# Mixture-of-experts stage: weights once per expert in a ring, gated rows scatter-added in DRAM, sums copied out

## The chip, the cores and the metric

One core of one Trainium2 chip runs the whole program in one launch. The metric is device microseconds (us) of an execution, lower is better. The five engines are named as in the profile: PE (TensorE, with PEld for its weight loads), DVE (VectorE), ACT (ScalarE), POOL (GpSimd) and SP (SyncE, which here only issues transfers). Everything is fp32 unless a shape says otherwise.

## The reference

One block of a transformer with a batch of 1, 2048 tokens of width 1024 and 256 context tokens. A modulated RMS norm and an input projection feed a short convolution, a state-space scan and windowed attention, whose outputs are projected and added to the residual. All of that is the same in both kernels. What follows it is the mixture of experts, and only this is changed:

```python
scores = sigmoid(t @ router_w)                       # t: 2048 x 1024, 32 experts
_, idx = top_k(scores + router_bias, 4)
wts = sel / sum(sel) * 2.5                           # sel: the 4 picked scores
hidden = silu(t @ w_exp_gate) * (t @ w_exp_up) * gates   # 128 hidden units an expert
y = hidden @ w_exp_down
y = y + (silu(t @ w_sh_gate) * (t @ w_sh_up)) @ w_sh_down
h = h + g2 * y                                       # residual, g2 a row of 1024
```

Each token thus has 4 of 32 experts, 8192 (token, expert) pairs in all. An expert's weights are 3 x 1024 x 128 floats, 1.5 MB.

## The kernel before, in words

Up to the expert loop the program computes the residual rows `hm` (stored to `h_d` by SP, L503), their normed form (stored to `x2_d`, L505), the router's choice (DVE, L1415 to L1497) and the shared expert. The router's choice sorts the pairs by expert into slots. Every expert is padded to whole tiles of 128 slots, and NT = 95 tiles are always worked, whatever the router picks. `tok_idx` says which token row stands in each slot, `w_idx` which rows of the expert weights a tile wants, `slot_idx` and `gate_k` where the four results of each token lie and how they are weighted. `shared_in`, `tokens` and `shared_down` are PE's work of this part (L1969, L1987, L1980); ACT copies the shared expert's rows into `y` (L926).

The expert loop works on one tile per step, all engines in software pipeline, as loops over 16 turns of 6 steps:

- POOL (`fetch`, L665 on) gathers the next tile's 128 token rows from `x2_d` (`gather_x`, 512 KB, L663) and the 1.5 MB weights of a tile (`gather_w`, L668) by indirect transfers, so every one of the 95 tiles gathers a full set of weights. There are three buffers of each. The weights' buffer comes free when `down` has been done (`yd_ps`).
- PE (`experts_step`, L2046) transposes the new rows in 8 matmuls (`turn_rows`, L2022), multiplies the hidden rows of two tiles earlier by the down weights (`down`, two matmuls of 128x512, L2031), then computes gate and up of the tile before in 16 matmuls of 128x128, with the weights as the stationary operand (`gate_and_up`, L2042). Its result has the hidden units on the partitions, as `down` wants its stationary operand. An fp32 matmul that isn't a transpose stands as two records in the profile.
- ACT and DVE each scale one half of the transposed rows out of PSUM (`turned`, L935 and L1505), ACT applies silu (L943), DVE multiplies it by up (`product`) and multiplies the result rows by the row g2 into `yo` (`send`, two pieces of 128x512; both under L968).
- SP stores each `yo` tile to `pair_d` (512 KB, L530), and once a turn loads a piece of `h_d` (L527) that DVE adds to `y` (`add_base`, L1531).

After the last tile POOL waits for the stores, and then gathers for each of the 16 tiles of tokens the 4 result rows of each token (L731, 64 gathers of 512 KB); DVE adds each with its gate into `y` (L1561, 64 instructions), and SP stores `y` to the output (L539).

An engine works its instructions in order, and a wait stops all that stands behind it. Semaphores of transfers count 16 for one transfer.

Of the kernel before, what the change touches and what calls it, by code (L numbers as in the profile page):

```python
# [28 lines left out]
P = 128  # L29
# [38 lines left out]
TB = 4  # L68
# [3 lines left out]
STEPS = 6  # L72
NT = (SEQ * TOPK - NR) // P + NR
TURNS = -(-NT // STEPS)
LAST = NT - (TURNS - 1) * STEPS
assert TURNS == SEQ // P
SETS = 4
# [12 lines left out]
def block_kernel(nc, a, out):  # L90
    ctx = ExitStack()
    with ctx:
# [92 lines left out]
        w_idx = cut(49984, NT).bitcast(U32)  # L185
        tok_idx = cut(50080, NT).bitcast(U32)
        slot_idx = cut(50176, NTILE, TOPK).bitcast(U32)
        gate_k = cut(50240, NTILE, TOPK)
# [3 lines left out]
        reached = cut(0, NT, NR)  # L192
# [5 lines left out]
        wx = [cut(20992 + 3 * D * i, 3, D) for i in range(3)]  # L198
        xg = cut(30208, 3, D)
        xT = cut(33280, 2, KD, P)  # L200
        hb = cut(35328, D)
        slx = cut(16384, 2, P)
        hx = cut(16640, 2, P)
        yo = cut(42496, 3, D)
        gb = cut(20992, SETS * TOPK, D)

# [28 lines left out]
        tok_cur = [sb(f"tok_cur{i}", [P, 1], U32) for i in range(STEPS)]  # L235
        w_cur = [sb(f"w_cur{i}", [P, 1], U32) for i in range(STEPS)]
        slot_cur = [[sb(f"slot_cur{i}_{k}", [P, 1], U32) for k in range(TOPK)] for i in range(SETS)]
# [14 lines left out]
        pair_t = pair_d.rearrange("(n p) d -> n p d", p=P)  # L252
        out_t = out.rearrange("(t p) d -> t p d", p=P)
# [66 lines left out]
        reached_done = sem("reached_done")  # L320
        shg_ps, shu_ps, sh_act, prod_done = sem("shg_ps"), sem("shu_ps"), sem("sh_act"), sem("prod_done")
        shy_ps, ysh_out = sem("shy_ps"), sem("ysh_out")
        tok_cur_done, w_cur_done = sem("tok_cur_done"), sem("w_cur_done")
        xg_in = [sem(f"xg_in{i}") for i in range(3)]
        wx_in = [sem(f"wx_in{i}") for i in range(3)]
        xt_ps, xt_act, xt_dve = sem("xt_ps"), sem("xt_act"), sem("xt_dve")
        hg_ps, hu_ps, sl_out, h_done = (sem(n) for n in ("hg_ps", "hu_ps", "sl_out", "h_done"))
        yd_ps, yo_done = sem("yd_ps"), sem("yo_done")
        yo_stored = [sem(f"yo_stored{i}") for i in range(3)]
        hb_in, base_mul, base_done = sem("hb_in"), sem("base_mul"), sem("base_done")  # L330
        slot_cur_done, sum_step, out_stored = sem("slot_cur_done"), sem("sum_step"), sem("out_stored")
        gb_in = [sem(f"gb_in{i}") for i in range(SETS)]

        block = ctx.enter_context(nc.Block())

        def first(it):

            return type(it) is int and it == 0

        def tiles_in(it):  # L340
            return LAST if type(it) is int and it == TURNS - 1 else STEPS

# [52 lines left out]
        def _(sp):  # L395
# [105 lines left out]
            for pp in range(NPP):  # L501
                sp.wait_ge(hm_done, pp + 1)
                sp.dma_start(h_d[TPB * pp:TPB * (pp + 1)].rearrange("t p d -> p t d"), hm).then_inc(h_stored, 16)  # L503
                sp.wait_ge(x2_scaled, pp + 1)
                sp.dma_start(x2_d[pp * BLK:(pp + 1) * BLK, :].rearrange("(t p) d -> p t d", p=P), xo[:, pp % 2])\  # L505
# [13 lines left out]
            sp.dma_start(wsh, a["w_sh"]).then_inc(wglu_wsh_in, 16)  # L519
            sp.wait_ge(shu_ps, TB)  # L520
            sp.wait_ge(prod_done, TB)

            def serve_turn(it):

                if not first(it):
                    sp.wait_ge(base_done, it)
                sp.dma_start(hb.unsqueeze(1), h_d[bass.ds(it, 1)].rearrange("n p d -> p n d")).then_inc(hb_in, 16)  # L527
                for s in range(tiles_in(it)):
                    sp.wait_ge(yo_done, it * (2 * STEPS) + 2 * (s + 1))
                    sp.dma_start(pair_t[bass.ds(it * STEPS + s, 1)].rearrange("n p d -> p n d"),  # L530
                                 yo[:, s % 3].unsqueeze(1)).then_inc(yo_stored[s % 3], 16)

            serve_turn(0)
            with sp.Fori(1, TURNS - 1) as it:
                serve_turn(it)
            serve_turn(TURNS - 1)
            with sp.Fori(0, NTILE) as t:
                sp.wait_ge(sum_step, t * TOPK + TOPK)
                sp.dma_start(out_t[bass.ds(t, 1)].rearrange("n p d -> p n d"), y[:, bass.ds(t, 1), :])\  # L539
                    .then_inc(out_stored, 16)  # L540
            sp.wait_ge(out_stored, 16 * NTILE)

        @block.gpsimd
        def _(pool):
# [91 lines left out]

            pool.wait_ge(cst_in, 48)
# [17 lines left out]
            def take_tok(it, s):  # L655
                pool.tensor_copy(tok_cur[s % STEPS][:, :], tok_idx[:, bass.ds(it * STEPS + s, 1)]).then_inc(tok_cur_done, 1)

            def take_w(it, s):
                pool.tensor_copy(w_cur[s % STEPS][:, :], w_idx[:, bass.ds(it * STEPS + s, 1)]).then_inc(w_cur_done, 1)  # L659

            def gather_x(it, s):

                pool.indirect_dma_start(xg[:, s % 3], None, x2_d,  # L663
                                        bass.IndirectOffsetOnAxis(ap=tok_cur[s % STEPS][:, :], axis=0)).then_inc(xg_in[s % 3], 16)

            def gather_w(s):
                i = s % 3
                pool.indirect_dma_start(wx[i].rearrange("p a b -> p (a b)"), None, a["w_exp"],  # L668
                                        bass.IndirectOffsetOnAxis(ap=w_cur[s % STEPS][:, :], axis=0)).then_inc(wx_in[i], 16)

            def fetch(it, s):

                n = it * STEPS + s
                static = type(n) is int
                if not (static and n + 1 >= NT):
                    pool.wait_ge(tok_cur_done, n + 2)
                    if not (static and n < 2):
                        pool.wait_ge(xt_ps, it * (2 * STEPS) + 2 * (s - 1))
                    if not (static and n + 2 >= NT):
                        take_tok(it, s + 2)  # L680
                    else:
                        pool.tensor_copy(tok_cur[(s + 2) % STEPS][:, :], tok_idx[:, 0:1]).then_inc(tok_cur_done, 1)
                    gather_x(it, s + 1)
                if not (static and n < 3):
                    pool.wait_ge(w_cur_done, n + 1)
                    pool.wait_ge(yd_ps, it * (2 * STEPS) + 2 * (s - 2))
                    if not (static and n + 1 >= NT):
                        take_w(it, s + 1)
                    else:
                        pool.tensor_copy(w_cur[(s + 1) % STEPS][:, :], w_idx[:, 0:1]).then_inc(w_cur_done, 1)  # L690
                    gather_w(s)

            def fetch_turn(it):
                for s in range(tiles_in(it)):
                    fetch(it, s)
# [1459 lines left out]
```

## Time and profile before

| What | Value |
|---|---|
| Median of 3 runs | 2115.12 us (2113.86 to 2115.47) |
| The profiled execution's own time | 2112.36 us |
| Its span, first to last instruction | 2110.6 us |
| Busy shares of the span | PE 88%, DVE 51%, POOL 27%, ACT 25% |
| Granted TensorE clock, mean | 0.942 |
| Moved by DMA | 402 MB, of it HBM read 313.5 MB, written 87.3 MB |

The profile is of one execution. "Granted clock" is the share of full speed that TensorE was given. A line number is one of the kernel printed above. Transfers are listed at their issuing engine, with the time from issue to landing, that is until the last of the 16 counts is in.

### The profile page before, as it was taken

Reading aid. Unit: us, or ns where it says so; the run is one execution under the profiler, and the core shown is the slowest. Engines: PE = TensorE matmul, PEld = TensorE weight load, DVE = VectorE, ACT = ScalarE, POOL = GpSimd, SP = SyncE. Lnnn points to the kernel's source line nnn. Section 1 sums busy time; section 2 is a strip of 40 time slices with the busy share of each in tenths; the row PEclk is TensorE's granted clock in tenths of the full one; section 3 lists DMA queues with packets and bytes.
Section 4 is the critical chain, followed back from the end, with each engine's and each line's share of the span. In section 5 each row is a group of like instructions: output and inputs, shape, how many; then the busy total and the mean of one; then the engine's idle time right before and its main releaser. Section 6 shows DMA issues by size and latency. Waiting matters only on the chain.

```text
span 2110.6 us, 29523 instructions
## 1 busy us (share of the span) xinstructions
PE 1852.1 (88%) x10889; PEld 1299.5 (62%) x10890; DVE 1073.1 (51%) x1980; ACT 534.3 (25%) x1274; POOL 560.1 (27%) x831
## 2 busy tenths in 40 slices
PE   6489999999979999989999999999999999999400
PEld 1367777677756666656455554578777778888300
DVE  8943443333257788963212125655445454554476
ACT  1101111110025566641112121422222222222100
POOL 5600000000024556530000000233333333333385
PEclk9599999999989999999999989999999999999855
DMA  8531101100052320031223130499999999999798
GB/s 306 200 82 28 28 28 28 28 8 8 6 186 100 137 66 18 25 117 65 84 76 120 60 137 3 150 371 418 417 418 408 411 419 424 426 425 423 280 367 320
DMA packets 115864, 402.04 MB, mean 190 GB/s; under 512 B 26688, under 2 KB 40000, under 8 KB 102976
## 3 DMA queue, kind: packets, MB, share of 16 engines
q0 software_dynamic: 39152, 241.98, 28.7%
q1 hardware_dynamic: 72400, 156.76, 20.2%
q10 hardware_dynamic: 4224, 2.10, 0.3%
q8 instruction: 59, 0.97, 0.2%
q14 instruction: 29, 0.24, 0.0%
HBM read 313.50 MB, written 87.29 MB: 190 GB/s over the span
## 4 chain that ended last, share of the span: by engine, by line
PE 72%; DMA 11%; DVE 9%; POOL 3%; issue 3%; ACT 2%; POOLq 0%; DVEq 0%; SPq 0%; ACTq 0%
PE banks L2042 11%; PE banks L1919 11%; PE banks L1615 11%; DMA arena<-in_w_exp,w_cur 9%; PE banks L2031 5%; PE banks L1704 5%; DVE arena L968 4%; PE banks L1792 3%; PE banks L1805 3%; PE banks L1711 3%; PE banks L1969 3%; PE banks L2022 3%; POOL arena L731 2%; PE banks L1943 2%; DVE arena L1140 1%
## 5 line engine op out<-in xcount | busy, mean ns | idle before, releaser
L2042 PEld LDWEIGHTS banks<-arena 128*128 128x128 f32 x3040 | 350.2, 192 | 76.5 <-issue 41.4
L2042 PE MATMUL banks<-arena 128*128 128x128 f32 x3040 | 358.2, 276 | 17.2 <-DMA arena<-in_w_exp,w_cur 16.0
L968 DVE TENSOR_TENSOR arena<-banks,arena 128x512 f32<-128x512 f32 (+1 forms) x243 | 153.9, 664 | 290.3 <-PE banks L1919 181.0
L968 DVE TENSOR_TENSOR arena<-arena 128x256 f32<-128x256 f32 (+13 forms) x415 | 292.2, 731 | 14.7 <-PE banks L1987 3.9
L1615 PE MATMUL banks<-arena 128*128 128x256 f32 x1056 | 236.4, 385 | 2.3 <-DVE arena L1140 2.3
L1919 PE MATMUL banks<-arena 128*128 128x512 f32 x512 | 230.9, 607 | 0.0
L1615 PEld LDWEIGHTS banks<-arena 128*128 128x128 f32 x1056 | 203.1, 193 | 31.4 <-DVE arena L1140 3.0
L935 ACT ACTIVATE arena<-banks,mod,scale 128x128 f32<-128x128 f32 x380 | 142.8, 456 | 182.8 <-PE banks L2022 182.8
L2031 PE MATMUL banks<-arena 128*128 128x512 f32 x380 | 179.1, 594 | 0.9 <-DVE arena L968 0.9
L1919 PEld LDWEIGHTS banks<-arena 128*128 128x128 f32 x512 | 97.7, 195 | 113.9 <-issue 113.9
L968 DVE TENSOR_TENSOR arena<-arena,banks 128x128 f32<-128x128 f32 (+1 forms) x111 | 29.8, 269 | 262.9 <-issue 214.1
L1505 DVE TENSOR_SCALAR arena<-banks,scale,mod 128x128 f32<-128x128 f32 x380 | 129.6, 403 | 49.3 <-PE banks L2022 49.1
L590 POOL DMA_DIRECT2D arena<-drvT_d x16 | 9.3, 583 | 522.2 <-PE banks L1659 522.2
L632 POOL TENSOR_SCALAR arena<-arena,rden 128x640 f32<-128x640 f32 (+1 forms) x128 | 98.5, 785 | 138.8 <-DVE rden L1306 138.8
L1704 PE MATMUL banks<-arena 128*128 128x512 f32 x256 | 112.5, 592 | 0.0
L1315 DVE TENSOR_REDUCE mx<-banks 128x2 f32<-128x1280 f32 (+1 forms) x64 | 93.2, 1456 | 35.9 <-PE banks L1778 35.1
L832 ACT ACTIVATE arena<-banks,negm 128x640 f32<-128x640 f32 (+1 forms) x128 | 99.5, 778 | 43.7 <-DVE negm L1318 43.7
L845 ACT ACTIVATE arena<-banks 128x512 f32<-128x512 f32 x140 | 83.7, 598 | 95.6 <-PE banks L1792 85.5
L668 POOL DMA_INDIRECT arena<-in_w_exp,w_cur x95 | 94.3, 992 | 50.4 <-issue 49.3
L1792 PE MATMUL banks<-ident,arena 128*128 128x128 f32 x624 | 98.2, 280 | 9.4 <-ACT arena L845 7.7
L1561 DVE SCALAR_TENSOR_TENSOR arena<-arena 128x1024 f32 x64 | 82.5, 1289 | 44.1 <-DMA arena<-pair_d,slot_cur 36.9
L659 POOL COPY w_cur<-arena 128x1 uint32 (+1 forms) x95 | 18.0, 190 | 313.5 <-PE banks L2031 313.2
(241 smaller groups left out, 2474.8 us busy)
## 6 DMA issues: line engine op xcount, KB each, us to landing
pair_d<-arena SPq DMA_DIRECT2D x95, 512.0 KB, 8.0
arena<-in_w_mod SPq DMA_DIRECT2D x12, 2048.0 KB, 8.1
arena<-in_x SPq DMA_DIRECT2D x16, 1024.0 KB, 5.7
h_d<-arena SPq DMA_DIRECT2D x8, 1024.0 KB, 5.3
x_d<-arena SPq DMA_DIRECT2D x8, 1024.0 KB, 4.0
arena<-h_d SPq DMA_DIRECT2D x16, 512.0 KB, 10.5
out<-arena SPq DMA_DIRECT2D x16, 512.0 KB, 6.2
arena<-in_w_in SPq DMA_DIRECT2D x2, 3072.0 KB, 15.8
```

Source lines behind the costliest of these rows:

```text
L632: ins = pool.tensor_scalar(p, p, rden[:, g % 2, j:j + 1], 1.0, ALU.mult, ALU.mult)
L668: pool.indirect_dma_start(wx[i].rearrange("p a b -> p (a b)"), None, a["w_exp"], bass.IndirectOffsetOnAxis(ap=w_cur[s % STEPS][:, :], axis ...
L832: act.activation(Pb[g % 3][:, h, 0:n], lines[:, at:at + n], ACT.Exp, bias=negm[:, g % 2, h:h + 1], scale=SCALE, accum_out=rs[:, g % 2, h:h ...
L935: ins = act.activation(xT[:, s % 2, k], PS[0][:, k * P:(k + 1) * P], ACT.Identity, scale=scale2[:, k:k + 1], bias=mod2[:, k:k + 1])
L968: return dve.tensor_tensor(o, x, z, op)
L1505: ins = dve.tensor_scalar(xT[:, s % 2, 4 + k], PS[1][:, k * P:(k + 1) * P], scale2[:, 4 + k:5 + k], mod2[:, 4 + k:5 + k], ALU.mult, ALU.add)
L1615: mm = pe.matmul(bank, w_in[:, k, col:col + P], xnT[:, b % 2, k], start=(k == 0), stop=(k == KD - 1))
L1704: mm = pe.matmul(PS[5][:, :], xnT[:, b % 2, k, t * P:(t + 1) * P], w_in[:, k, COL_Q:COL_Q + 512], start=(k == 0), stop=(k == KD - 1))
L1792: mm = pe.transpose(PS[6][:, h * P:(h + 1) * P], Pb[g % 3][:, 2 * ab + kv, at:at + P], ident[:, :])
L1919: mm = pe.matmul(PS[r], mixT[:, k, (TPB * pp + t) * P:(TPB * pp + t + 1) * P], w_out[:, k, half], start=(k == 0), stop=(k == KD - 1))
L2031: pe.matmul(PS[2 + h], hx[:, s % 2], wx[s % 3][:, 2, h * 512:(h + 1) * 512], start=True, stop=True)\
L2042: mm = pe.matmul(PS[4 + 2 * m + s % 2][:, 0:P], wx[s % 3][:, m, k * EF:(k + 1) * EF], xT[:, s % 2, k], start=(k == 0), stop=(k == KD - 1))
```

## The change

It touches the mixture of experts alone. Weights: SP loads each expert's 1.5 MB once, in the order of the experts, into a ring of 4 places, and tells PE over `w_ready`; PE reads from SBUF into registers which expert a tile wants and where in the ring it stands. The rows of `x2_d` get 32 more columns with the token's gates, so that a gather brings them along; POOL picks the tile's expert's column. Gate and up are now one product of 8 matmuls of 128x256 with the tokens as the stationary operand, after which PE transposes the hidden rows and ACT copies them back (`turn_h`, `turned_h`). DVE's `send` multiplies by the gate and by g2. POOL scatters the 128 rows into `acc_d` with an accumulating transfer, one at a time, since tiles can name the same row. `acc_d` begins as the residual rows (in the place of `h_d`); the shared expert's rows, with g2 multiplied into its down weights, are added to it by four accumulating transfers of 2 MB. Slots without a token get rows of their own past the 2048. At the end SP and ACT each copy half of `acc_d` to the output. All loops over tiles are unrolled.

```diff
-STEPS = 6
+RING = 4
+ROWS = SEQ + P
+XW = D + NR
+HOLD = 8
...
-        h_d = nc.dram_tensor("h_d", [NTILE, P, D], F32).ap()
-        x2_d = nc.dram_tensor("x2_d", [SEQ, D], F32).ap()
-        pair_d = nc.dram_tensor("pair_d", [NT * P, D], F32).ap()
+        x2_d = nc.dram_tensor("x2_d", [ROWS, XW], F32).ap()
+        acc_d = nc.dram_tensor("acc_d", [ROWS, D], F32).ap()
...
+            sp.wait_ge(gates_done, 1)
+            sp.dma_start(x2_d[0:SEQ, D:XW].rearrange("(t p) r -> p t r", p=P), rt[5]).then_inc(rows_ready, 16)
+            def load_expert(e):
+                sp.dma_start(ring[:, (e % RING) * 3 * D:(e % RING + 1) * 3 * D], a["w_exp"][e * P:(e + 1) * P, :])\
+                    .then_inc(ring_in[e % RING], 16)
+            def announce(e):
+                sp.wait_ge(ring_in[e % RING], 16 * (e // RING + 1))
+                sp.sem_inc(w_ready, 1)
+            sp.wait_ge(shg_ps, TB)
             sp.wait_ge(shu_ps, TB)
             sp.wait_ge(prod_done, TB)
-            def serve_turn(it):
...
+            for e in range(RING):
+                load_expert(e)
+            for e in range(RING - 1):
+                announce(e)
+            sp.wait_ge(idx_done, 1)
+            for e in range(NR - RING):
+                announce(e + RING - 1)
+                last = sp.value_load(used_w[0:1, e:e + 1], min_val=2, max_val=2 * NT)
+                sp.wait_ge(yd_ps, last)
+                load_expert(e + RING)
+            announce(NR - 1)
+            sp.wait_ge(scattered, 16 * NT)
+            sp.dma_start(out[0:SEQ // 2, :], acc_d[0:SEQ // 2, :]).then_inc(out_stored, 16)
+            sp.wait_ge(out_stored, 32)
...
+            pool.memset(zero, 0.0).then_inc(zero_done, 1)
...
+            pool.wait_ge(wglu_wsh_in, 32)
+            pool.tensor_tensor(wsh[:, 2], wsh[:, 2], g2bc, ALU.mult).then_inc(shared_scaled, 1)
...
+            def add_shared(b):
+                pool.wait_ge(ysh_out, 8 * (b + 1))
+                pool.dma_start(acc_d[b * TW:(b + 1) * TW, :].rearrange("(t p) d -> p t d", p=P), y[:, 4 * b:4 * b + 4],
+                               accum_op=ALU.add).then_inc(shared_added, 16)
+            pool.wait_ge(h_stored, 16 * NPP)
+            for b in range(TB - 1):
+                add_shared(b)
...
+            def take_tok(n):
+                link(pool.tensor_copy(tok_cur[n % 4][:, :], tok_idx[:, n:n + 1]))
+            def gather(n):
+                if n >= 3:
+                    pool.wait_ge(xt_ps, 2 * (n - 2))
+                    pool.wait_ge(gate_done, n - 2)
+                pool.indirect_dma_start(xg[:, n % 3], None, x2_d,
+                                        bass.IndirectOffsetOnAxis(ap=tok_cur[n % 4][:, :], axis=0)).then_inc(xg_in[n % 3], 16)
+            def take_gate(n):
+                e = pool.value_load(exp_col[0:1, n:n + 1], min_val=0, max_val=NR - 1)
+                pool.wait_ge(xg_in[n % 3], 16 * (n // 3 + 1))
+                if n >= 4:
+                    pool.wait_ge(yo_done, 2 * (n - 3))
+                pool.tensor_copy(gate[:, n % 4:n % 4 + 1], xg[:, n % 3, bass.ds(e + D, 1)]).then_inc(gate_done, 1)
+            def scatter(n):
+                pool.wait_ge(yo_done, 2 * (n + 1))
+                if n >= 1:
+                    pool.wait_ge(scattered, 16 * n)
+                link(pool.tensor_copy(row_cur[n % 2][:, :], tok_idx[:, n:n + 1]))
+                pool.indirect_dma_start(acc_d, bass.IndirectOffsetOnAxis(ap=row_cur[n % 2][:, :], axis=0), yo[:, n % HOLD],
+                                        None, compute_op=ALU.add).then_inc(scattered, 16)
...
+            for n in range(2):
+                take_tok(n)
+            gather(0)
+            add_shared(TB - 1)
+            for n in range(NT + 3):
+                if n + 2 < NT:
+                    take_tok(n + 2)
+                if n + 1 < NT:
+                    gather(n + 1)
+                if n < NT:
+                    take_gate(n)
+                if n == 3:
+                    pool.wait_ge(shared_added, 16 * TB)
+                if n >= 3:
+                    scatter(n - 3)
...
+            def turned_h(n):
+                act.wait_ge(ht_ps, n + 1)
...
+                act.activation(hT[:, n % 2], PS[6 + n % 2][:, 0:P], ACT.Copy).then_inc(ht_out, 1)
...
+                    dve.scalar_tensor_tensor(out=yo[:, n % HOLD, half], in0=PS[2 + h], scalar=gate[:, n % 4:n % 4 + 1],
+                                             in1=g2bc[:, half], op0=ALU.mult, op1=ALU.mult).then_inc(yo_done, 1)
...
+            def turn_h(n):
+                pe.wait_ge(h_done, n + 1)
...
+                pe.transpose(PS[6 + n % 2][:, 0:P], hx[:, n % 2], ident[:, :]).then_inc(ht_ps, 1)
+            def place(n):
+                return pe.value_load(ring_at[0:1, n:n + 1], min_val=0, max_val=(RING - 1) * 3 * D)
+            def gate_and_up(n):
+                need = pe.value_load(need_w[0:1, n:n + 1], min_val=1, max_val=NR)
+                at = place(n)
+                pe.wait_ge(w_ready, need)
...
+                for k in range(KD):
+                    w = ring[:, bass.ds(at + k * EF, 2 * D)].rearrange("p (m c) -> p m c", c=D)[:, :, 0:EF]
+                    mm = pe.matmul(PS[4 + n % 2][:, 0:2 * EF], xT[:, n % 2, k], w, start=(k == 0), stop=(k == KD - 1))
+                mm.then_inc(gu_ps, 1)
+            def down(n):
+                at = place(n)
+                pe.wait_ge(ht_out, n + 1)
...
+                    pe.matmul(PS[2 + h], hT[:, n % 2], ring[:, bass.ds(at + 2 * D + h * 512, 512)], start=True, stop=True)\
+                        .then_inc(yd_ps, 1)
+            for n in range(NT + 2):
+                if n < NT:
+                    turn_rows(n)
+                if 0 <= n - 2:
+                    turn_h(n - 2)
+                if 0 <= n - 1 < NT:
+                    gate_and_up(n - 1)
+                if 0 <= n - 2:
+                    down(n - 2)
```

ACT also zeroes the 128 spare rows of `x2_d` and `acc_d` in five transfers ahead of its `statistics(0)`. DVE no longer computes `gate_k` and `slot_idx` (L1462, L1465, L1471), and after the first `oh_t` piece it computes the tables that the registers read (`expert_tables`) in the place of `w_idx`: the same comparison and sum (L1484, L1487), then ten small instructions. The last lines of the loop in which DVE summed `y`, POOL gathered `pair_d` and SP stored `y` are removed.

## Rows read from the trace of the kernel before

**Rows 1.** Stretches: start:end, us; busy us (count) by engine, PEclk, DMA share, GB/s
```profile
1300.00:1364.00 64.00, 62.62 (x224) 30.77 (x223) 48.42 (x52) 21.64 (x37) 15.82 (x17) 1.00 0.27 104
1364.00:1981.00 617.00, 596.66 (x4180) 490.39 (x4179) 307.27 (x697) 169.14 (x475) 211.66 (x368) 1.00 0.99 406
1981.00:2110.60 129.60, 0.00 (x0) 0.00 (x0) 82.51 (x64) 0.00 (x0) 92.22 (x128) 0.51 0.89 328
```

**Rows 2.** Timeline of one step of the expert loop: start, us, engine, line, what
```profile
1604.47 1.04 PE L2022 MATMUL banks<-ident,arena 128*128 128x128 f32 x8
...
1605.34 1.88 PE L2031 MATMUL banks<-arena 128*128 128x512 f32 x4
...
1607.06 3.73 PE L2042 MATMUL banks<-arena 128*128 128x128 f32 x32
1607.46 0.18 POOL L659 COPY w_cur<-arena 128x1 uint32 x1 [3.64 <-PE banks L2031]
1608.17 0.96 POOL L668 DMA_INDIRECT arena<-in_w_exp,w_cur  x1 [0.53 <-issue]
...
1610.63 1.04 PE L2022 MATMUL banks<-ident,arena 128*128 128x128 f32 x8
...
1611.27 1.50 ACT L935 ACTIVATE arena<-banks,mod,scale 128x128 f32<-128x128 f32 x4 [1.95 <-PE banks L2022]
```

**Rows 3.** What PE and POOL waited for, 1364 to 1981: us, times, longest
```profile
PE banks L2042 <- DMA arena<-in_w_exp,w_cur: 16.0, 24, 1.5
...
POOL w_cur L659 <- PE banks L2031: 313.2, 91, 4.9
```

**Rows 4.** Transfers issued from 1400 to 1950: total, then KB each, median us to landing
```profile
DMA packets 38779, 230.53 MB, mean 419 GB/s; under 512 B 4314, under 2 KB 4314, under 8 KB 27873
...
pair_d<-arena SPq DMA_DIRECT2D x85, 512.0 KB, 8.1
...
arena<-in_w_exp,w_cur POOLq DMA_INDIRECT x86, 11.6
arena<-x_d,tok_cur POOLq DMA_INDIRECT x85, 12.4
```

**Rows 5.** Timeline of the input projection: fp32 matmuls of 256 columns
```profile
512.56 7.17 PE L1615 MATMUL banks<-arena 128*128 128x256 f32 x32
```

**Rows 6.** Gathers of 512 KB issued from 1340 to 1372, median us to landing
```profile
arena<-x_d,tok_cur POOLq DMA_INDIRECT x5, 5.0
```

**Rows 7.** A load and a store of 1 MB issued from 700 to 1100
```profile
arena<-in_x SPq DMA_DIRECT2D x4, 1024.0 KB, 4.9
...
x_d<-arena SPq DMA_DIRECT2D x3, 1024.0 KB, 4.0
```

**Rows 8.** Timeline of the loop's opening
```profile
1356.94 0.21 DVE L1497 CAST arena<-arena 128x95 uint32<-128x95 f32 x1
...
1357.67 0.96 POOL L663 DMA_INDIRECT arena<-x_d,tok_cur  x1 [0.15 <-POOL tok_cur L656]
...
1363.81 1.09 PE L2022 MATMUL banks<-ident,arena 128*128 128x128 f32 x8 [0.69 <-ACT arena L926]
...
1366.15 1.06 PE L2022 MATMUL banks<-ident,arena 128*128 128x128 f32 x8 [1.25 <-ACT arena L935]
...
1371.61 0.70 PE L2031 MATMUL banks<-arena 128*128 128x512 f32 x1
```

**Rows 9.** Timeline of the router's end: PE's shared expert, DVE's index work
```profile
1339.60 7.06 PE L1980 MATMUL banks<-arena 128*128 128x512 f32 x16
1339.79 5.72 DVE L968 TENSOR_TENSOR arena<-arena 128x2048 bf16<-128x2048 f32 x3 [1.84 <-PE banks L1987]
```

**Rows 10.** Timeline of the loop's end and of the last addition
```profile
1979.25 1.48 DVE L968 TENSOR_TENSOR arena<-banks,arena 128x512 f32<-128x512 f32 x2 [1.29 <-PE banks L2031]
...
2101.79 5.57 DVE L1561 SCALAR_TENSOR_TENSOR arena<-arena 128x1024 f32 x4 [0.66 <-DMA arena<-pair_d,slot_cur]
```

**Rows 11.** Stretch 1250 to 1275, columns as in the first group
```profile
1250.00:1275.00 25.00, 21.35 (x96) 16.59 (x95) 8.82 (x25) 10.74 (x21) 0.44 (x2) 0.66 0.45 168
```

More of the change, by code:

```diff
@@ L197, in block_kernel @@
         y = cut(0, NTILE, D)
[L198 to L201, printed above, removed]
+        ring = cut(20992, RING * 3 * D)
+        xg = cut(33280, 3, XW)
+        xT = cut(36448, 2, KD, P)
+        yo = cut(38496, HOLD, D)
         slx = cut(16384, 2, P)
         hx = cut(16640, 2, P)
-        yo = cut(42496, 3, D)
-        gb = cut(20992, SETS * TOPK, D)
+        hT = cut(16896, 2, P)
+        gate = cut(17152, 4)
+        zero = cut(20480, 512)
         ident = sb("ident", [P, P])
@@ L1496, in _ @@
                                           op0=ALU.mult, op1=ALU.add))
-            dve.tensor_copy(tok_idx, tok_f[:, 0:NT]).then_inc(idx_done, 1)
-            def turned(it, s):
-                dve.wait_ge(xt_ps, it * (2 * STEPS) + 2 * (s + 1))
-                if not (first(it) and s < 2):
-                    dve.wait_ge(hu_ps, it * STEPS + (s - 1))
+            link(dve.tensor_scalar(pad, tok_f[:, 0:NT], 0.0, pad_row, ALU.is_equal, ALU.mult))
+            dve.scalar_tensor_tensor(out=tok_idx, in0=tok_f[:, 0:NT], scalar=-1.0, in1=pad, op0=ALU.add,
+                                     op1=ALU.add).then_inc(idx_done, 1)
@@ L1507, in turned, with product, send @@
                 ins.then_inc(xt_dve, 1)
-            def send(it, s):
-                if not (first(it) and s < 3):
-                    dve.wait_ge(yo_stored[s % 3], it * 32 + 16 * (s // 3))
+            def product(n):
+                dve.wait_ge(sl_out, n + 1)
+                if n >= 2:
+                    dve.wait_ge(ht_ps, n - 1)
+                tt(hx[:, n % 2], slx[:, n % 2], PS[4 + n % 2][:, EF:2 * EF], ALU.mult).then_inc(h_done, 1)
+            def send(n):
+                dve.wait_ge(gate_done, n + 1)
+                if n >= HOLD:
+                    dve.wait_ge(scattered, 16 * (n - HOLD + 1))
@@ L1524, in experts_step @@
-            def experts_step(it, s):
-                turned(it, s)
-                if not (first(it) and s < 2):
-                    send(it, s - 2)
-                if not (first(it) and s < 1):
-                    product(it, s - 1)
-            def add_base(it):
-                base = y[:, bass.ds(it, 1), :]
-                tt(base, base, g2bc.unsqueeze(1), ALU.mult).then_inc(base_mul, 1)
-                dve.wait_ge(base_mul, it + 1)
-                dve.wait_ge(hb_in, it * 16 + 16)
-                tt(base, base, hb.unsqueeze(1), ALU.add).then_inc(base_done, 1)
@@ L1539, in experts_turn @@
-            def experts_turn(it):
-                for s in range(tiles_in(it)):
-                    experts_step(it, s)
-                    if s == 3:
-                        add_base(it)
-            dve.wait_ge(ysh_out, 2 * NTILE)
-            experts_turn(0)
-            with dve.Fori(1, TURNS - 1) as it:
-                experts_turn(it)
-            experts_turn(TURNS - 1)
-            send(TURNS - 1, LAST - 2)
-            product(TURNS - 1, LAST - 1)
-            send(TURNS - 1, LAST - 1)
@@ new lines, in send @@
+                    dve.scalar_tensor_tensor(out=yo[:, n % HOLD, half], in0=PS[2 + h], scalar=gate[:, n % 4:n % 4 + 1],
+                                             in1=g2bc[:, half], op0=ALU.mult, op1=ALU.mult).then_inc(yo_done, 1)
+            dve.wait_ge(ysh_out, 2 * NTILE)
+            dve.wait_ge(rows_ready, 96)
+            for n in range(NT + 2):
+                if n < NT:
+                    turned(n)
+                if 0 <= n - 1 < NT:
+                    product(n - 1)
+                if 0 <= n - 2:
+                    send(n - 2)
@@ L2046, in experts_step @@
-            def experts_step(it, s):
-                turn_rows(it, s)
-                if not (first(it) and s < 2):
-                    down(it, s - 2)
-                if not (first(it) and s < 1):
-                    gate_and_up(it, s - 1)
             pe.wait_ge(ysh_out, 2 * NTILE)
             pe.wait_ge(idx_done, 1)
-            for s in range(STEPS):
-                experts_step(0, s)
-            with pe.Fori(1, TURNS - 1) as it:
-                for s in range(STEPS):
-                    experts_step(it, s)
```

301 lines of the change are left out of this document (99 added, 202 removed).

## The prediction

> **What bounds the kernel now.** I read the stretches first [rows 1]. Up to 1364 us PE is busy nearly all the time and DMA is not (share 0.27). From 1364 to 1981, the expert loop, both are full: PE is busy 596.7 of 617 us and the DMA share is 0.99 at 406 GB/s. From 1981 to the end PE does nothing; POOL gathers, DVE adds and DMA is at 0.89. So there are three parts to price: the opening, 95 steps, and a tail of 129.6 us.
>
> The timeline of one step says what PE needs of it [rows 2]: from one L2022 to the next it is 6.16 us, made of 0.87 for the eight transposes, 1.72 for `down` and 3.57 for gate and up (differences of the starts). 95 such steps are 585 us; from the first transposes to the last `send` it took 616.9 [rows 8, 10], or 6.49 a step. Of the 32 us between them, 16.0 are PE's waits for weights [rows 3]. POOL is not a limit: it waited 313.2 us for PE before it fetched weights. The transfers show the second limit [rows 4]: 230.53 MB in 550 us is 419 GB/s, and 2.7 MB a step at that rate is 6.4 us. Gathers that land in 5.0 us when little else moves [rows 6] take 12.4 here. So PE and DMA limit the loop together, and taking DMA's load away alone gives back about 30 us at most. The rest of the gain can only be in the tail, and the danger is any new wait above 6.2 us a step.
>
> **PE's step.** The eight transposes (0.87) and `down` (1.72) stay. Gate and up become 16 records of 256 columns: 32 of them took 7.17 us with the last one's tail, 0.22 each [rows 5], so 3.5 us. The transpose of the hidden rows adds 0.87 / 8 = 0.11. The sum is 6.2 us. Its copy by ACT (near 0.3 us, behind the 1.50 of `turned` [rows 2]) must be in before `down`, which stands behind 3.5 us of gate and up, so it is hidden; with PE late for any reason that cover only grows. DVE does less than before, as `add_base` goes. DMA carries, a step, 0.54 MB of rows, 0.53 MB of weights (1.57 MB x 32 / 95) and a scatter that reads 0.52 MB twice and writes it, 1.05 MB if both reads count: 2.1 MB, or 5.1 us at 419 GB/s, no longer a limit by its bytes.
>
> **The scatter chain.** This is what I expect to set the step. `scatter(n)` waits on POOL until `scatter(n - 1)` has landed, and behind it stand the next gather and the next gate. Between two scatters POOL also does a register load, three small copies and a gather (0.96 us [rows 2]), some 3.5 us in all, inside the landing time. So the step is P = landing + restart. No row shows an accumulating transfer. Nearest is the gather of 512 KB, 5.0 us [rows 6]; a store lands 0.9 us sooner than a load of the same 1 MB [rows 7]; the second read of 0.52 MB costs 1.25 us at 419 GB/s [rows 4]. That gives 5.35 us alone. The weights now come on SP's queue beside it: 1.26 us of transfer a step, half of it in the scatter's way, 0.6 us. The restart is the index copy, 0.18, with a gap of 0.15 to 0.53 before the transfer [rows 8, 2] and the wake-up, 0.6 in all. P = 6.6 us. From below, landing in 5.35 with a restart of 0.35 is 5.7, less than PE's 6.2, so P is 6.2 then. From above, a 512 KB store in today's loop took 8.1 us [rows 4], P = 8.7; the furthest row, today's gather at 12.4, would give 13, which I leave outside the range, since it belongs to DMA at 1.01 of its share. I take 6.6, near the quiet row, since DMA would be busy 5.1 of 6.6 us.
>
> The Trainium skill ("DMA: Bandwidth & Descriptors", Anatomy of one DMA) has a POOL-issued transfer take about 2.0 us plus bytes over 436 GB/s. By that rule a scatter of 512 KB with two reads would land in 4.4 us, the chain would never be late, and PE would set the step (the first rival). The trace is against it: the quiet gathers took 5.0 us where the rule has 3.2.
>
> **The opening.** Before, `idx_done` came at 1357.15, the first gather went at 1357.67, PE turned tile 0 at 1363.81 and tile 1 at 1366.15 [rows 8]. PE's second group of shared rows starts at 1339.60 [rows 9] and the fourth is out 0.7 us before tile 0's transposes [rows 8], so a group takes 8.2 us and the third is out at about 1355.5. Then the third of the shared expert's accumulating transfers (2 MB) goes, and the fourth at 1363.8, ahead of tile 1's gather on the same queue. Each moves 4.2 MB by the count above, 10 us. So tile 0 comes at about 1368 and tile 1 at about 1379, 13 us later than before. `down(0)` stood at 1371.61 [rows 8]; it moves by 13 and by 3.6, since gate and up of tile 1 now stand ahead of it, and the `send` behind it ends at 1390. That is when the first scatter can go. If the second read is free it is 1380; at half this speed 1410. A drop of TensorE's clock in these waits, as between 1250 and 1275 at 0.66 granted [rows 11], would cost some 5 us of it, hidden if the scatters are the limit.
>
> Costed at nothing: DVE's index work loses eight instructions and gains about ten smaller ones; its cover is PE's shared expert, 7.06 us of L1980 and a wait for DVE's 5.72 and one short instruction [rows 9]. The pieces that PE waits for there are the same in both kernels; the new tables stand after the first and are covered unless they end later than PE's first group (then by the difference, at most 2 us). The gates' store, the product of the shared weights with g2 on POOL, and the zeroed rows lie beside PE's 62.6 of 64 us before 1364 [rows 1] or earlier; the five transfers on ACT stand ahead of `statistics(0)`, which waits for a whole projection. Uncovered they would be 5 us together. The ring's loads run three experts ahead.
>
> **The tail.** Before: 131 us from the last `send` starting at 1979.25 to the end [rows 10]. Now: the last scatter's landing, then 8.4 MB copied from DRAM to DRAM, which no row shows. At 419 GB/s it is 20 us; if the engines read and write in turn, 40. I take 30 between them, as nothing speaks for either end, and 2.5 for start and landing.
>
> **The sum.** The span is 1390 + 95 P + 32 = 1422 + 95 P. With P = 6.6 it is 2049 us, against 2110.6. The profiled execution's own time was 2112.36, 1.8 above its span, and the median is 2.8 above that; I add both, and predict 2054 us. Equal to before is P = 7.25, only 0.65 us of a transfer's landing away.
>
> **Rivals.**
> - *PE sets the step.* The scatter lands in under 5.6 us, P = 6.2: 2011, told as 2016. For it: 5.35 alone. Against: weights beside it and the restart. Chance 0.20.
> - *The scatter chain is slow.* An accumulating transfer must fetch a row of DRAM, add and write it, and if these don't overlap it lands like today's stores, at 8.1: P = 8.7, span 2249, told as 2253. The place is POOL's wait for the scatter before; it decides against the change from P = 7.25, that is a landing over 6.65 us. For it: two reads, and rows to DRAM that are strewn. Against: DMA has room now. Chance 0.30.
> - *Registers hold PE.* PE reads three registers from SBUF in each step, and ten of its matmuls take their address from one. The nearest row is POOL's gap ahead of a transfer, 0.53 us in the loop with registers against 0.15 outside it [rows 2, 8]: 0.38 x 3 over 6.2 is P = 7.3, told as 2122; nothing, if PE's queue still holds work. Chance 0.12, as the read is asked for with `down` and eight transposes still to run. The Trainium skill ("DMA: Bandwidth & Descriptors", Latency and other measured facts) has about 600 ns as the floor of a `tensor_load`; three of them in the open would make P = 8.0 and 2187 us.
> - *Near the old time*, P of 7.1 to 7.4 by the parts above. Chance 0.06.
> - That it doesn't do what it says: 32 loads instead of 95 are written out in the program, so no chance is kept; but the bytes saved are no gain beyond 30 us, as PE needs its 6.2.
>
> **How the numbers follow.** The forecast (P from 6.35 to 7.1, 2030 to 2101) has 0.32, PE's case 0.20, the slow chain 0.30, registers 0.12, and near the old time 0.06, of which 0.04 within 0.2% (4 us, what a measurement of this kernel can tell) and 0.02 slower. Faster 0.52, same 0.04, slower 0.44. The range goes from 2008 (PE's case with a copy of 20 us) to 2240 (P = 8.55), leaving the slow chain's upper third out. The forecast's own range is 2030 to 2101.
>
> **What would show it.** In the changed profile: POOL's index copy ahead of the scatter waits for the scatter before it, nearly every step; scatters land in near 6 us; PE's wait at L2022's successor is for rows gathered behind them, some 0.4 us a step; the ring's weights are waited for nowhere; loads by PE show no idle time at gate and up; the copy to the output takes 20 to 40 us; DMA's share in the loop is about 0.75. I am wrong if a landing is over 6.7 us, if PE idles ahead of gate and up with rows and weights landed, or if the opening is later than 1410.

## The result, and the profile after

The changed kernel takes 2186.4 us (median of 4 runs, 2178.0 to 2190.7) where the kernel before takes 2115.07; the ratio is 1.033, with a 95% interval of 1.030 to 1.037. It is 71 us slower. I had forecast 2054 us and a gain. The whole range that I gave, 2008 to 2240 us, holds the result, but it was wide enough for either sign and says nothing for the forecast. The profiled execution took 2190.71 us, its span is 2188.9. DMA moves 273 MB instead of 402: the traffic saved is there, and the time isn't.

The stretches of the changed kernel, to be read against [rows 1] (columns as there):

```profile
1300.00:1364.00 64.00, 63.31 (x226) 30.97 (x223) 43.94 (x53) 21.49 (x36) 9.54 (x9) 1.00 0.49 146
1364.00:1400.00 36.00, 8.12 (x31) 6.76 (x31) 2.73 (x8) 3.60 (x9) 6.67 (x13) 0.57 0.95 220
...
1700.00:1800.00 100.00, 85.46 (x371) 63.36 (x370) 41.00 (x91) 25.04 (x77) 39.98 (x64) 0.95 0.78 202
...
2150.00:2189.00 39.00, 0.00 (x0) 0.00 (x0) 0.00 (x0) 0.00 (x0) 1.77 (x2) 0.54 0.80 242
```

Up to 1364 nothing changed for PE. Then come 36 us in which PE works 8; the loop, in which PE is busy 85% and DMA 78% (75% over the whole chain from 1410 to 2150), so neither is full; and a tail of 39 us in the place of 129.6. The loop now ends near 2155 instead of 1981.

What the loop waits for stands in the waits of PE and POOL over the whole of it (engine, line, what was waited for: us, times, longest):

```profile
PE banks L1985 <- DMA arena<-x_d,tok_cur: 101.1, 30, 18.8
PE banks L2009 <- issue: 26.3, 58, 1.0
```
```profile
POOL row_cur L690 <- DMA acc_d<-arena,row_cur: 353.8, 93, 8.1
POOL acc_d L691 <- POOL row_cur L690: 49.7, 94, 0.9
```

Before, POOL waited for PE [rows 3]. Now it waits 93 times for the scatter before, and PE waits for rows whose gather stood behind POOL's wait. The timeline of two steps shows the chain:

```profile
1703.61 0.18 POOL L690 COPY row_cur<-arena 128x1 uint32<-128x1 uint32 x1 [2.88 <-DMA acc_d<-arena,row_cur]
1704.30 1.60 POOL L691 DMA_INDIRECT acc_d<-arena,row_cur  x1 [0.51 <-POOL row_cur L690]
...
1706.38 1.00 POOL L674 DMA_INDIRECT arena<-x_d,tok_cur  x1 [0.27 <-POOL tok_cur L668]
...
1708.26 0.33 SPq L517 DMA_DIRECT2D arena<-in_w_exp  x1
...
1710.75 0.18 POOL L690 COPY row_cur<-arena 128x1 uint32<-128x1 uint32 x1 [3.18 <-DMA acc_d<-arena,row_cur]
1711.44 1.61 POOL L691 DMA_INDIRECT acc_d<-arena,row_cur  x1 [0.51 <-POOL row_cur L690]
...
1719.02 0.18 POOL L690 COPY row_cur<-arena 128x1 uint32<-128x1 uint32 x1 [4.27 <-DMA acc_d<-arena,row_cur]
1720.02 1.60 POOL L691 DMA_INDIRECT acc_d<-arena,row_cur  x1 [0.81 <-POOL row_cur L690]
```

From scatter to scatter it is 7.14 us, and 8.58 once an expert's weights have been asked for at 1708.26. The opening and the end of the chain:

```profile
1365.01 1.36 POOL L658 DMA_DIRECT2D acc_d<-arena  x1 [4.48 <-ACT arena L902]
...
1382.86 1.94 PE L1985 MATMUL banks<-ident,arena 128*128 128x128 f32 x8 [18.78 <-DMA arena<-x_d,tok_cur]
...
1393.89 1.97 PE L1985 MATMUL banks<-ident,arena 128*128 128x128 f32 x8 [9.09 <-DMA arena<-x_d,tok_cur]
...
1410.06 1.64 POOL L691 DMA_INDIRECT acc_d<-arena,row_cur  x1 [0.52 <-POOL row_cur L690]
...
2154.90 1.59 POOL L691 DMA_INDIRECT acc_d<-arena,row_cur  x1 [0.47 <-POOL row_cur L690]
2160.95 0.61 SPq L540 DMA_DIRECT2D out<-acc_d  x1
```

These rows are the whole account. The first scatter goes at 1410.06, the last at 2154.90: 744.8 us for 94 steps, P = 7.92 (P is the time of one step, from scatter to scatter). The last lands 6.0 us later, and the copy takes the 28 us to 2188.9. Compared with my sum of 1390 + 95 P + 32 the opening is 20 us late, the end from the last scatter on is 34 us where the sum has 6.6 + 32, so 5 less, and P is 1.32 us too long, which is 124 us in 94 steps: 2049 + 20 - 5 + 124 is the span.

### The profile page after: what moved, and what is told of

Its sections match the earlier page's. It is cut to its first block, busy times and chain, and to the rows that moved or that the text cites. A ratio compares the mean times of both kernels' runs of the same rounds, so it can differ in the third digit from the quotient of the medians.

```text
span 2188.9 us, 27609 instructions
## 1 busy us (share of the span) xinstructions
PE 1903.6 (87%) x9465; PEld 1289.4 (59%) x9465; DVE 979.1 (45%) x1885; ACT 550.3 (25%) x1369; POOL 555.6 (25%) x802
## 4 chain that ended last, share of the span: by engine, by line
PE 52%; DMA 32%; DVE 8%; issue 4%; ACT 2%; POOL 1%; POOLq 0%; SPq 0%; DVEq 0%; ACTq 0%
DMA acc_d<-arena,row_cur 29%; PE banks L1577 10%; PE banks L1881 10%; PE banks L1666 5%; DVE arena L951 4%; PE banks L1754 3%; PE banks L1767 3%; PE banks L1673 3%; PE banks L1931 3%; DMA arena<-x_d,tok_cur 2%; PE banks L1905 1%; DVE arena L1123 1%; PE banks L1944 1%; PE banks L1728 1%; PE banks L1721 1%
## 5 line engine op out<-in xcount | busy, mean ns | idle before, releaser
L2009 PE MATMUL banks<-arena 128*128 x1520 | 376.1, 404 | 34.5 <-issue 26.3
L2009 PEld LDWEIGHTS banks<-arena 128*128 128x128 f32 x1520 | 300.0, 203 | 94.2 <-issue 53.1
L951 DVE TENSOR_TENSOR arena<-arena 128x256 f32<-128x256 f32 (+13 forms) x383 | 252.2, 687 | 17.5 <-PE banks L1951 8.5
L1881 PE MATMUL banks<-arena 128*128 128x512 f32 x512 | 230.8, 607 | 0.0
L1577 PEld LDWEIGHTS banks<-arena 128*128 128x128 f32 x1056 | 204.0, 194 | 31.1 <-DVE arena L1123 3.0
L1985 PE MATMUL banks<-ident,arena 128*128 128x128 f32 x760 | 111.8, 296 | 101.1 <-DMA arena<-x_d,tok_cur 101.1
L1985 PEld LDWEIGHTS banks<-ident,arena 128*128 128x128 f32 x760 | 95.3, 152 | 159.9 <-DMA arena<-x_d,tok_cur 110.6
L2018 PE MATMUL banks<-arena 128*128 x380 | 178.7, 593 | 0.5 <-ACT arena L918 0.5
L691 POOL DMA_INDIRECT acc_d<-arena,row_cur x95 | 152.5, 1605 | 51.1 <-POOL row_cur L690 49.7
L1881 PEld LDWEIGHTS banks<-arena 128*128 128x128 f32 x512 | 97.9, 195 | 113.6 <-issue 113.6
L951 DVE TENSOR_TENSOR arena<-banks,arena 128x512 f32<-128x512 f32 (+1 forms) x53 | 32.4, 611 | 289.5 <-PE banks L1881 179.9
L1515 DVE SCALAR_TENSOR_TENSOR arena<-banks,arena 128x512 f32<-128x512 f32 x190 | 142.7, 751 | 35.8 <-PE banks L2018 31.4
L1666 PE MATMUL banks<-arena 128*128 128x512 f32 x256 | 112.5, 593 | 0.0
L690 POOL COPY row_cur<-arena 128x1 uint32<-128x1 uint32 x95 | 17.4, 183 | 367.0 <-DMA acc_d<-arena,row_cur 353.8
```

The lines of the kernel that those rows point to most:

```text
L691: pool.indirect_dma_start(acc_d, bass.IndirectOffsetOnAxis(ap=row_cur[n % 2][:, :], axis=0), yo[:, n % HOLD], None, compute_op=ALU.add).th ...
L951: return dve.tensor_tensor(o, x, z, op)
L1515: dve.scalar_tensor_tensor(out=yo[:, n % HOLD, half], in0=PS[2 + h], scalar=gate[:, n % 4:n % 4 + 1], in1=g2bc[:, half], op0=ALU.mult, op1 ...
L1577: mm = pe.matmul(bank, w_in[:, k, col:col + P], xnT[:, b % 2, k], start=(k == 0), stop=(k == KD - 1))
L1666: mm = pe.matmul(PS[5][:, :], xnT[:, b % 2, k, t * P:(t + 1) * P], w_in[:, k, COL_Q:COL_Q + 512], start=(k == 0), stop=(k == KD - 1))
L1881: mm = pe.matmul(PS[r], mixT[:, k, (TPB * pp + t) * P:(TPB * pp + t + 1) * P], w_out[:, k, half], start=(k == 0), stop=(k == KD - 1))
```

## The experiments

The ratios are each against the kernel before on the same chip. Where I give P, it is the time from the first to the last scatter divided by 94.

**A plain scatter.**

```diff
-    ... yo[:, n % HOLD], None, compute_op=ALU.add).then_inc(scattered, 16)
+    ... yo[:, n % HOLD], None).then_inc(scattered, 16)
```

> The changed kernel with the scatter as a plain write instead of an addition (the sums are left out: a row keeps the last writer's data). If the second read of each row is what a landing pays for, it falls from 6.0 to about 4.8 us in quiet steps (1.25 us by 0.52 MB at 419 GB/s), and the weights then cost a step less too: 95 steps give back 115 to 150 us, 2186 goes to about 2050. If a landing is latency that a second read hides behind, it stays at 5.8 to 6.0 us and the time within 20 us of 2186.

It took 2066 us, ratio 0.977 (0.974 to 0.980), P = 6.64. The program still waits for each scatter before the next; only the addition is gone, and 120 us with it. But with a landing this short the chain is the limit in half of the steps only, as POOL's waits from 1400 to 2150 show:

```profile
POOL row_cur L690 <- DMA acc_d<-arena,row_cur: 175.1, 46, 8.3
POOL row_cur L690 <- DVE arena L1515: 142.3, 48, 9.3
```

In the others it waits for DVE's `send`, that is for rows that PE and DVE have yet to finish. Some 30 steps are still over 8 us long, and from 1900 on, where no weights are loaded, nearly all take 6.15, PE's time. So 120 us is what the addition cost until the next limit was reached, and not its whole price a step. The transfers issued from 2000 us on, where the weights are all in (KB left out for indirect ones, median us to landing), for the changed kernel and for this one:

```profile
acc_d<-arena,row_cur POOLq DMA_INDIRECT x23, 5.8
arena<-x_d,tok_cur POOLq DMA_INDIRECT x19, 5.2
```
```profile
acc_d<-arena,row_cur POOLq DMA_INDIRECT x5, 3.3
```

The addition costs a landing 2.5 to 2.9 us (over the whole loop the medians are 6.2 and 3.3), twice the 1.25 us that I had for the second read. A part is POOL's own instruction, by the groups of POOL's instructions of the two kernels (busy us, mean ns):

```profile
L691 POOL DMA_INDIRECT acc_d<-arena,row_cur x74 | 118.9, 1606 | 40.6 <-POOL row_cur L690 39.1 <-issue 1.4
```
```profile
L691 POOL DMA_INDIRECT acc_d<-arena,row_cur x92 | 90.6, 985 | 38.7 <-POOL row_cur L690 37.7 <-PE banks L1985 1.0
```

1.61 us instead of 0.99 for the same 128 rows.

**Half the rows.**

```diff
-    bass.IndirectOffsetOnAxis(ap=row_cur[n % 2][:, :], axis=0), yo[:, n % HOLD],
+    bass.IndirectOffsetOnAxis(ap=row_cur[n % 2][0:64, :], axis=0), yo[0:64, n % HOLD],
```

> The changed kernel with the accumulating scatter of 64 of the 128 rows of each tile (the other rows' sums are left out). A plain scatter of all rows landed in 3.3 us and an accumulating one in 6.2. If the extra 2.9 us is a rate (0.52 MB at 180 GB/s), the landing falls to about 4.2 us with 64 rows, and the chain of steps to PE's, a time near 2080. If it is a latency paid once, the landing falls only by the 0.6 us that half of the bytes take, to 5.6, and the time to about 2130.

2096 us, ratio 0.992 (0.989 to 0.994), P = 6.99. The time can't decide between the theories: in the quiet steps the chain is already under PE's 6.15 us, and some 27 steps over 8 us hold P up. The landing can, and by it neither theory holds alone. The accumulating landing is 4.7 us in its quiet stretch (issued 1950 to 2050) against 5.8 for all the rows:

```profile
acc_d<-arena,row_cur POOLq DMA_INDIRECT x17, 4.7
```

Half of the bytes take off 1.1 us, so by an estimate all of them are 2.2 of the 5.8 us and 3.6 don't depend on the bytes. If the plain scatter's bytes go at the 419 GB/s of [rows 4], they are 1.25 of its 3.3 us and 2.05 the rest. Then the addition adds about 1 us by its rate and 1.5 us paid once a transfer, 0.6 of it in POOL's instruction. What the other 0.9 is, no row says. The split is rough: over the whole loops the medians are 6.2 and 4.8, which by the same working makes the addition's rate about 1.6 us and the part paid once 1.4. The edit also halves rows and bytes together, so which of them the rate goes by stays open.

**No weight loads after the first four experts.**

```diff
+            announce(RING - 1)
...
-                announce(e + RING - 1)
+                sp.sem_inc(w_ready, 1)
                 last = sp.value_load(...)
                 sp.wait_ge(yd_ps, last)
-                load_expert(e + RING)
-            announce(NR - 1)
```

> The changed kernel with the weights of the first four experts only; the other 28 loads are left out. In the trace of the change the steps without a weight load near are 6.6 to 7.1 us long and some 30 are 8.4 to 12.0. If the loads of 1.5 MB make those long, all steps become 6.6 to 7.0 us, the chain of 94 falls from 745 to about 640 us, and the time to about 2080. If the long steps come from the gathers or from PE, they stay and the time stays over 2160.

2116 us, ratio 1.002 (1.000 to 1.003), P = 7.13. The long steps are gone (2 are over 8 us, against 28), so the loads made them, but I had too much for it: the chain went from 744.8 to 669.7 us, 75 and not 105. That is 2.7 us for each of 28 loads, where the 1.57 MB alone are 3.75 us at 419 GB/s: over two thirds of the weights' transfer went straight into the chain. Also, with no weights on DMA in the loop the kernel only reaches the time of the kernel before. Its stretch over the chain:

```profile
1410.00:2075.00 665.00, 593.91 (x2666) 439.12 (x2664) 291.39 (x644) 178.01 (x549) 291.43 (x454) 1.00 0.69 148
```

DMA 0.69, PE 594 of 665 us: nothing is full, and the step is still 0.9 us over PE's 6.2.

**No shared rows added.**

```diff
-            for b in range(TB - 1):
-                add_shared(b)
...
-            add_shared(TB - 1)
...
-                if n == 3:
-                    pool.wait_ge(shared_added, 16 * TB)
```

> The changed kernel with the four accumulating transfers of the shared expert's rows left out. If they are what makes the opening late, tile 0's rows land near 1365, tile 1's near 1368, the first scatter goes at about 1385 instead of 1410, and the time falls by about 25 us to 2161; the steps are unchanged. If the scatter chain had slack to take up a late opening, the time would stay at 2186.

2169 us, ratio 1.024 (1.021 to 1.028), against 1.033 for the change: about 19 us. Tile 0 is turned and the first scatter goes (PE's timeline, POOL's timeline):

```profile
1365.64 1.09 PE L1980 MATMUL banks<-ident,arena 128*128 128x128 f32 x8 [0.69 <-ACT arena L897]
...
1382.72 1.65 POOL L689 DMA_INDIRECT acc_d<-arena,row_cur  x1 [0.29 <-POOL row_cur L688]
```

27 us earlier than with them. P is 7.98, near enough unchanged, but its 0.06 us over 94 steps takes back 5 of the 27. An opening in front of a chain without slack is not made up for later.

**PE without registers, in the changed kernel.**

```diff
-    return pe.value_load(ring_at[0:1, n:n + 1], ...)
+    return (n * NR // NT % RING) * 3 * D
...
-    need = pe.value_load(need_w[0:1, n:n + 1], ...)
-    pe.wait_ge(w_ready, need)
+    pe.wait_ge(w_ready, n * NR // NT + 1)
```

SP's wait before each load becomes a constant in the same way.

> The changed kernel with PE's and SP's places in the ring as constants (tile n takes expert n*32/95, so the values computed are others, and the weight loads are evenly spaced); the register loads of PE and SP are left out. If registers hold PE, the 0.47 us ahead of gate and up go and the time falls by 45 us or more. If the scatter chain sets the step, PE's idle time only moves elsewhere, P stays at 7.7 to 8.0 and the time within 20 us of 2186.

2200 us, ratio 1.040 (1.036 to 1.044), P = 8.00. PE's wait named "issue" is gone, and the wait for rows grew by 42 us instead (PE's waits from 1410 to 2150, the changed kernel and this one):

```profile
PE banks L1985 <- DMA arena<-x_d,tok_cur: 73.2, 28, 5.1
PE banks L2009 <- issue: 26.3, 58, 1.0
```
```profile
PE banks L1984 <- DMA arena<-x_d,tok_cur: 115.4, 45, 5.2
```

It is some 0.7% above the change, but the two intervals (1.036 to 1.044 and 1.030 to 1.037) touch, so that is no clear difference. With no registers on PE half of the steps are still 6.7 to 7.2 us long and none is shorter, so the registers don't set the quiet steps either.

**Two arrays of sums.** This takes the chain apart with all of the work kept. Lines that are only named are given in short.

```diff
+        sums = (acc_d, acc2_d)
...
-                if n >= 1:
-                    pool.wait_ge(scattered, 16 * n)
+                if n >= 2:
+                    pool.wait_ge(scattered[n % 2], 16 * (n // 2))
...
-                pool.indirect_dma_start(acc_d, ..., compute_op=ALU.add).then_inc(scattered, 16)
+                pool.indirect_dma_start(sums[n % 2], ..., compute_op=ALU.add).then_inc(scattered[n % 2], 16)
...
-    add_shared: pool.dma_start(acc_d[...], y[:, 4 * b:4 * b + 4], accum_op=ALU.add)
+    sp.dma_start(acc2_d[...], y[:, 4 * b:4 * b + 4])
...
-            sp.dma_start(out[0:SEQ // 2, :], acc_d[0:SEQ // 2, :])
+            for c in range(8): load acc_d to y (SP), acc2_d to y2 (ACT), add on DVE, store
```

> The changed kernel with two arrays of sums: even tiles are scattered into one, odd tiles into the other, so a scatter waits for the one before the last; the second array begins as the shared expert's rows by plain stores (the four accumulating transfers go), and at the end the halves are loaded to SBUF, added by DVE and stored. If one scatter at a time is what sets 7.9 us a step, P falls to PE's 6.2 plus the 0.47 seen ahead of gate and up, 6.7; first scatter 1385, last lands at 2021, 60 us for 25 MB at 419 GB/s: 2085. If DMA itself is the limit with accumulation (share 0.77 of 7.9 us is 6.1 us of work a step and two in flight add no speed), P stays over 7.2 and the time is 2130 or more.

2078 us, ratio 0.984 (0.981 to 0.986), P = 6.51. Its loop:

```profile
1400.00:1990.00 590.00, 569.65 (x2602) 426.63 (x2601) 283.23 (x629) 174.79 (x539) 281.56 (x443) 1.00 0.91 237
```

DMA goes to 0.91 with the loop's transfers as before, so it had not been the limit at 0.78; the serial wait had. POOL no longer waits for scatters but for DVE's `send` (its waits from 1400 to 2150, to be read against the 353.8 us above):

```profile
POOL row_cur L699 <- DVE arena L1526: 204.5, 83, 5.6
```

Single scatters now take longer to land (7.3 us in the median, from 1400 to 1990), and POOL waits for one only once, 0.3 us. The first goes at 1387.75, with the 8 MB of shared rows as plain stores on SP's queue; which of the two, the plain stores or the other queue, makes that opening earlier was not separated.

**PE without registers, with two arrays.** The two edits above together.

> The two arrays of sums, with PE's and SP's places in the ring as constants (tile n takes expert n*32/95, so other values are computed) and their register loads left out. Once the scatters don't set the step, the 0.47 us ahead of gate and up should count: 95 steps give back up to 45 us against the kernel with two arrays alone. If registers are free behind PE's queue, less than 8 us.

2045 us, ratio 0.968 (0.965 to 0.971), P = 6.27: 33 us less than with the registers. The same edit gave nothing in the changed kernel, so there the chain hid the registers.

**Registers read earlier.**

```diff
             for n in range(NT + 2):
+                if 0 <= n - 1 < NT:
+                    regs[n - 1] = (pe.value_load(need_w[0:1, n - 1:n], ...), place(n - 1))
                 if n < NT:
                     turn_rows(n)
...
-                need = pe.value_load(need_w[0:1, n:n + 1], min_val=1, max_val=NR)
-                at = place(n)
+                need, at = regs[n]
...
-                at = place(n)
+                at = regs[n][1]
```

> The kernel with two arrays of sums, with PE's register loads for gate and up moved ahead of the transposes of the next tile, and the third load (for the down product) dropped, since the register of gate and up is kept. The values are the same. With constants in the place of all registers that kernel took 33 us less (2045 against 2078). If the loads' place in PE's program was what cost it, most of it comes back: 2046 to 2055. If the register-addressed matmuls themselves cost it, it stays at 2075 or more.

2049 us, ratio 0.970 (0.968 to 0.973), P = 6.30. This kernel computes all that the reference asks for and is 65 us faster than the kernel before and 137 us faster than the change. So the loads were the cost, and not the addresses in the matmuls. Since the edit moves two loads and drops the third, it doesn't show how much is the place and how much the number. PE's waits in the loop, with two arrays, and with the loads moved:

```profile
PE banks L2023 <- issue: 12.1, 22, 0.7
PE banks L1999 <- DMA arena<-x_d,tok_cur: 8.1, 11, 1.4
```
```profile
PE banks L1999 <- DMA arena<-x_d,tok_cur: 13.1, 21, 1.7
PE banks L2031 <- ACT arena L927: 0.5, 1, 0.5
```

The 12.1 us that bear the name are half of the 24 between the two spans; I can't place the rest in single rows.

**The weights' half of the change, in the kernel before.**

```diff
-                if not (static and n < 3): ... take_w(it, s + 1) ... gather_w(s)
...
-                pe.wait_ge(wx_in[s % 3], it * 32 + 16 * (s // 3 + 1))
+                pe.wait_ge(wx_in[s % 3], 16)
```

> The kernel before with the weights gathered for the first three tiles only (later tiles use those; other values are computed). It shows what taking the weights off DMA is worth by itself. PE's 6.16 us a step is the floor: the loop falls from 617 to about 588 us, and the time by 25 to 30 us to 2087. If the loop were bound by DMA and not by PE, it would fall further, by over 60 us.

2087 us, ratio 0.988 (0.985 to 0.991). The loop with 0.53 of DMA:

```profile
1364.00:1954.00 590.00, 585.58 (x4172) 493.83 (x4172) 306.96 (x696) 168.02 (x472) 125.43 (x183) 1.00 0.53 180
```

PE is busy 585.6 of 590 us. Loading each expert once can't give more than about 27 us in the loop of this kernel, whatever it saves on DMA.

## Why the prediction was wrong

- **The bound before**: right. PE's 6.16 us is the floor, and the run without weight gathers gave the 27 us for which I had written "about 30 at most".
- **PE's step**: the size was right (6.2 forecast; P = 6.27 and 6.30 where nothing else waits). The chance for the registers was put on the wrong question: they cost 29 to 33 us where PE is the limit, and nothing where the scatters are, since both waits lie beside each other. The prediction's sum for three register loads in the open, P = 8.0 and 2187 us, meets the measured 2186 by chance: without the registers it took 2200. What I had named as the sign of that rival, idle time at gate and up, did appear (58 times, 26.3 us), and cost nothing.
- **The scatter chain** is the step that failed. The mechanism was right, that the step is landing plus restart, and the sizes were not. Forecast: 5.35 landing + 0.6 for weights + 0.6 restart, 6.6. Measured: a landing of 6.3 (the median without weight loads), 0.80 for the weights (75 us over 94 steps) and 0.8 left for the restart, 7.9. The largest miss is the addition, 2.5 to 2.9 us and not 1.25: I priced it as bytes, though by the run with half the rows it also has a part paid once a transfer, and POOL's own instruction grows by 0.6 us. The plain part, 4.1 us by my differences, measured 3.3, which took back some of it. All three terms came out too low. My own sign of being wrong, a landing over 6.7 us, did not show: the median is 6.2 in the change, and the chain lost by the three small misses together. I had written that 0.65 us of landing would turn the sign; the terms together missed by twice that.
- The page rule cited there from the Trainium skill ("DMA: Bandwidth & Descriptors", Anatomy of one DMA), about 2.0 us plus bytes over 436 GB/s, is further off: 4.4 us with two reads against 5.8 measured. By that rule the chain would never have been late. The plain scatter's 3.3 us does agree with it (3.2).
- **The rivals**: the time fell between my forecast and the slow chain's 2253, on the rival's side of P = 7.25. The rival's place, and its condition of a landing over 6.65 us, named the cause when the weights are counted in; its price took the stores of a saturated loop, 8.1 us, which was too much.
- **The opening**: 1410 and not 1390 for the first scatter. That is the end of my bound by luck, as the bound stood for transfers at half the speed, and one of them took 9.8 us where I had 10. I priced the third and fourth transfer of shared rows as if the queue were empty. The ring's 6.3 MB (15 us at 419 GB/s) and the first accumulating transfers were still in it: the ring's loads, which I had put at nothing since they run three experts ahead, go by the same DMA. The GB/s of the changed kernel from 1330 to 1370, in 40 slices of 1 us, show both:

```profile
GB/s 0 0 0 172 295 393 418 438 418 442 422 406 406 430 369 283 315 328 340 283 328 242 258 201 217 213 217 213 209 209 217 205 217 213 213 209 217 213 209 209
```

  First the ring at over 400, and from 1353 on the accumulating transfers, at 205 to 217, apart from gathers that queue behind them. At such a rate 2.1 MB take 9.8 us; 15 us of ring from 1333.5 and three of them end at 1378 by this estimate, and PE starts on the rows of the gather behind them at 1382.86. (The prediction's 8.2 us for a group of shared rows is 7.8 by its own rows, (1363.1 - 1339.6) / 3; it moves nothing here.)
- **The tail**: within 5 us. The copy from DRAM to DRAM took 28 us for 8.4 MB, against 32 with its start and landing.
- **The work costed at nothing** stayed at nothing: PE is busy 63.3 of the 64 us before 1364.

The sign came from chances of 0.52 against 0.44, so it rested mostly on the price of a scatter, for which no row stood.

## What to carry to other kernels

Where a change puts a transfer and its semaphore into a serial loop, the step is latency plus restart plus whatever other traffic gets in between, and the bytes saved elsewhere are not the measure; look for that chain first and ask whether its price is known at all. A read-add-write chain on one array can be cut by giving alternate steps an array of their own, here worth 108 us, with an opening 22 us earlier and a tail 36 us longer in it. Register loads belong ahead of work that the engine still has to do, not directly ahead of the instruction that uses them, and one that is kept need not be read again; here both together gave 29 us.

## What the runs showed of the hardware

- An accumulating indirect scatter of 128 rows of 4 KB to DRAM lands in 5.8 us in the last steps of the loop (6.3 over the whole loop without weight loads), a plain one in 3.3; 64 rows accumulating in 4.7. POOL's instruction is 1.61 us against 0.99.
- The direct accumulating transfers of 2 MB moved 205 to 217 GB/s from 1353 on, half of the 419 of plain traffic, with DMA near full (share 0.95 at 220 GB/s from 1364 to 1400, gathers included).
- Weight loads of 1.5 MB on SP's queue lengthen the serial chain on POOL's queue by 2.7 us each, with DMA's mean share at 0.78.
- In the 36 us in which PE works 8, its granted clock is 0.57, near the lower of its two levels (1.2 GHz), and the eight transposes after them take 1.94 us instead of 1.04. In the loop after it the granted clock is 0.95 in the stretch shown; POOL waited there for the scatter before and not for PE, so that cost nothing the waits show.
